# A streaming encoder layer on eight cores: the normed rows of two token blocks turned by DMA instead of TensorE

## The chip, the cores and the metric

The kernel runs on all 8 NeuronCores of one Trainium2 chip, one program on each, with other data on each core and no exchange between them. The metric is the device time of the slowest core, in microseconds (us). Each core has TensorE (PE: matrix products, and transposes as products with an identity), VectorE (DVE), ScalarE (ACT), GpSimd (POOL) and SyncE (SP), and 16 DMA engines that serve the transfers that POOL, SP and ACT ask for.

## The reference, cut to what matters

One encoder layer with a retention mixer and a short-convolution mixer, a gated merge, an output projection, a LayerNorm, a gated feed-forward part (SwiGLU) and a second LayerNorm. The change touches only the passage from the first LayerNorm to the up-projection:

```python
m = jax.nn.sigmoid(gr) * r + jax.nn.sigmoid(gc) * c
h = layer_norm(DEEPNORM_ALPHA * x + m @ w_o, ln1_g, ln1_b)
a, b = jnp.split(h @ w_up, 2, axis=-1)              # 1024 -> 2 x 2816
y = layer_norm(DEEPNORM_ALPHA * h + (jax.nn.silu(a) * b) @ w_down, ln2_g, ln2_b)
```

Each core has one prompt stream of 2048 frames and four running streams of 64 frames, with a model width of 1024.

## The kernel before

**Tiles and blocks.** The 2304 tokens of a core are worked off in three token blocks, s = 0, 1, 2, of 768 tokens each. A block is six row tiles t = 0..5 of 128 tokens, and two chunks (`ci`, or `chunk(t)`): chunk 0 holds tiles 0 to 2, chunk 1 tiles 3 to 5. For each block the kernel runs the retention heads, the convolution, the merge (steps `("M", s, c, ci, name)`), the output projection (`("OUT", s, t, nh)`, two halves of 512 columns for each row tile), the up-projection (`("UP", s, j, ci, "UA"/"UB")`, j = 0..21 blocks of 128 feed-forward channels) and the down-projection (`DN`).

**One list of steps.** The generator `steps()` (line 185) writes out the order of all steps by hand. Every engine's program walks the same list and does its part of each step, waiting on semaphores where it needs another engine's result; each engine and each DMA queue is in order. In the stretch that the change touches, the list reads:

```python
yield from [gr6, gc6, O(0, 0), O(0, 1), r6, L(0), co6, O(1, 0), gr7, O(1, 1), L(1), gc7, O(2, 0), T(0), O(2, 1), r7, co7, L(2),
            O(3, 0), T(1), O(3, 1), O(4, 0), L(3), O(4, 1), T(2), ("next", s), L(4), O(5, 0), e0[0], O(5, 1), e0[1], e0[2], T(3), L(5),
            e0[3], e0[4], e0[5], T(4), e0[6], e0[7], e0[8], T(5), e0[9], e0[10], e0[11]]
```

`O(t, nh)` is an output projection. After it, DVE adds the residual and takes the row statistics. `L(t)` is the LayerNorm of row tile t on DVE: `centre` (line 1113), then `spread` (line 1116), which writes the normed rows h as bf16 into one of four 128x1024 buffers, `hb[t % 4]`, and raises `h_cast`. POOL computes the root between the two (line 1293).

**The turn.** The up-projection needs h with its channels on the partitions. Step `T(t)`, that is `("HT", s, t)`, turns tile t: PE makes eight 128x128 transposes into one PSUM bank (line 891) and ACT copies the bank into `hT` (line 1014). `hT` lies in the same memory (`R3`) as the convolution's result, which the `CO` steps read.

**Up-projection.** `e0` are the up-projection steps of chunk 0 for the first `NEARLY` = 6 row blocks j, 12 steps of eight matmuls each (line 901). They wait for tiles 0 to 2. Then come the same six j on chunk 1, which wait for tiles 3 to 5, and after that both chunks of each further j.

**The next block.** At `("next", s)` POOL asks for both chunks of the next block's x (line 1289, a transfer that casts f32 to bf16, two per block), and SP asks for the first state of the next block (line 1331). The other weights are asked for by POOL too (line 1285): the class `Plan` keeps 12 places of 512 KB (in HBM traffic, as bf16) and issues a load at the step at which a place comes free. Block 0 loads f32 weights with a cast and stores them back as bf16; blocks 1 and 2 load the bf16 copies.

**Transposes by DMA that are already there.** SP issues the turn of gated retention outputs (line 1377, 128x512 bf16 each) and, in blocks 1 and 2, of the keys (line 1364, 128x384 each).

Of the kernel before, what the change touches and what calls it, by code (L numbers as in the profile page):

```python
# [153 lines left out]
def chunk(t):  # L154
    return 0 if t < NT // 2 else 1
# [4 lines left out]
    return (1, 2, 3, 4) if s == 0 else tuple(range(NT))  # L160


NEARLY = 6


TURNS = [(s, h, t) for s in range(NST) for h in range(H) for t in by_dma(s)]
# [18 lines left out]
def steps():  # L185

    yield ("init",)
    for ci in range(2):
        for w in "KQ":
            yield ("QK", 0, 0, w, ci, 0)  # L190
            yield ("QK", 0, 0, w, ci, 1)
            yield ("rope", 0, 0, w, ci)
    for kh in range(2):
        for t in range(NT):
            yield ("V0", kh, t)
    for s in range(NST):
        yield ("G", s, 0, 0)
        yield ("KT", s, 0, 0)
        yield ("S", s, 0, 0)
        yield ("cast", s, 0, 0)  # L200
        if s > 0:
            yield ("ldSs", s, 1)
        conv = [("CV", s, c, ci, j) for c in range(8) for ci in range(2) for j in "XCB"]
        if s > 0:
            conv[1:6] = [conv[3], conv[1], conv[2], conv[4], conv[5]]
        prev = None
        for h in range(H):
            if h + 1 < H:
                qk = [("QK", s, h + 1, w, ci, hf) for ci in range(2) for w in "KQ" for hf in range(2)]
                v = [("V", s, h + 1, t) for t in range(NT)]  # L210
                fill = [qk[0:2], qk[2:4], qk[4:6] + v[0:1], v[1:3], qk[6:8] + v[3:4], v[4:6]]
            else:
                fill = [conv[3 * t:3 * t + 3] for t in range(NT)]
            for t in range(NT):
                n1 = (h, t + 1) if t + 1 < NT else (h + 1, 0) if h + 1 < H else None
                later = []
                if n1:
                    yield ("G", s, *n1)
                    yield ("KT", s, *n1)
                yield fill[t][0]  # L220
                later += after(fill[t][0])
                yield ("O", s, h, t)
                if prev:
                    yield ("OT", s, *prev)
                if n1 and (kind(s, n1[1]) == 1 or n1[1] == first_prompt(s)):
                    yield ("cast", s, *n1)
                yield fill[t][1]
                later += after(fill[t][1])
                if n1:
                    yield ("S", s, *n1)  # L230
                yield ("U", s, h, t)
                yield ("gated", s, h, t)
                yield from later
                for u in fill[t][2:]:
                    yield u
                    yield from after(u)
                prev = (h, t)
        conv = conv[3 * NT:]
        if s + 1 < NST:
            yield ("ldcs", s + 1, 0)  # L240
            yield ("ldcs", s + 1, 1)
        for i, u in enumerate(conv):
            if i == 2:
                yield ("OT", s, *prev)
                yield ("ldln", s, 0)
            yield u
            yield from after(u)
        for t in range(4):
            yield ("ldx", s, t)
        for c in range(6):  # L250
            for ci in range(2):
                for name in ("GR", "GC", "R", "CO"):
                    yield ("M", s, c, ci, name)
        for c in (6, 7):
            for name in ("GR", "GC", "R", "CO"):
                yield ("M", s, c, 0, name)
        gr6, gc6, r6, co6, gr7, gc7, r7, co7 = [("M", s, c, 1, name) for c in (6, 7) for name in ("GR", "GC", "R", "CO")]
        e0 = [("UP", s, j, 0, name) for j in range(NEARLY) for name in ("UA", "UB")]

        def O(t, nh):  # L260
            return ("OUT", s, t, nh)

        def L(t):
            return ("lnb", s, t)

        def T(t):
            return ("HT", s, t)
        yield from [gr6, gc6, O(0, 0), O(0, 1), r6, L(0), co6, O(1, 0), gr7, O(1, 1), L(1), gc7, O(2, 0), T(0), O(2, 1), r7, co7, L(2),
                    O(3, 0), T(1), O(3, 1), O(4, 0), L(3), O(4, 1), T(2), ("next", s), L(4), O(5, 0), e0[0], O(5, 1), e0[1], e0[2], T(3), L(5),
                    e0[3], e0[4], e0[5], T(4), e0[6], e0[7], e0[8], T(5), e0[9], e0[10], e0[11]]  # L270
        for j in range(NEARLY):
            yield ("UP", s, j, 1, "UA")
            yield ("UP", s, j, 1, "UB")
            yield ("ln1", s, j)
        yield ("ldln", s, 1)
        for j in range(NEARLY, NJ):
            for ci in range(2):
                yield ("UP", s, j, ci, "UA")
                yield ("UP", s, j, ci, "UB")
        for t in range(NT):  # L280
            yield ("DN", s, t, 0)
        if s + 1 < NST:
            qk = [("QK", s + 1, 0, w, ci, hf) for ci in range(2) for w in "KQ" for hf in range(2)]
            done = 0
            for t in range(NT):
                yield ("DN", s, t, 1)
                if t > 0:
                    yield ("fin", s, t - 1)
                upto = -(-len(qk) * (t + 1) // NT)
                for u in qk[done:upto]:  # L290
                    yield u
                    yield from after(u)
                done = upto
            yield ("fin", s, NT - 1)
            for t in range(NT):
                yield ("V", s + 1, 0, t)
        else:
            for t in range(NT - 1):
                yield ("DN", s, t, 1)
                if t < NT - 2:  # L300
                    yield ("fin", s, t)
            yield ("DL", 0)
            yield ("fin", s, NT - 2)
            yield ("DL", 1)
            yield ("end",)
# [11 lines left out]
class Plan:  # L317
# [72 lines left out]
    def visit(self, st):  # L390
# [17 lines left out]
        elif k in "VG":  # L408
            self.take(st)
            self.give(st)  # L410
            return [(a[0], (k, a[1], 0)), (a[0], (k, a[1], 1))]
        elif k == "KT" and a[0] > 0:
            pass
        elif k in ("KT", "S", "HT") or k == "OT" and a[2] not in by_dma(a[0]):
            self.take(st)
# [105 lines left out]
def build_program(cdec):  # L521
# [43 lines left out]
    with es:  # L565
# [116 lines left out]
        ln_in = landing("ln")  # L682
        id_in, vec_in, mask_in, wc_in, halo_in = [landing(n) for n in ("id", "vec", "mask", "wc", "halo")]
        turned = [landing(f"turned{i}") for i in range(8)]
        k_turned = [[landing(f"k_turned{ci}{hf}") for hf in range(2)] for ci in range(2)]
        y_out = [landing(f"y{t}") for t in range(NT)]
        yl_out = [landing(f"yl{q}") for q in range(2)]
# [41 lines left out]
        def two_tiles_before(s, h, t):  # L729
            n = (s * H + h) * NT + t - 2  # L730
            return n // (H * NT), n // NT % H, n % NT

        def rs(s, h, t):

# [8 lines left out]
        def tensor_program(pe):  # L743
# [10 lines left out]
            for st in order:  # L754
# [121 lines left out]
                elif k == "OUT":  # L876
# [6 lines left out]
                            pe.wait_ge(*merged.ev((s, 4 * kh + i, chunk(t))))  # L883
                            mm = pe.do.matmul(ps[:, :], mT(4 * kh + i, t * 128, t * 128 + 128), wk(i), start=(kh == 0 and i == 0), stop=(kh == 1 and i == 3))  # L884
                    mm.then_inc(full[plan.bank[st]], 1)
                elif k == "HT":
                    _, s, t = st
                    pe.wait_ge(*h_cast.ev((s, t)))
                    ps = bank(st)[:].bitcast(BF16)
# [3 lines left out]
                elif k == "UP":  # L893
                    _, s, j, ci, name = st
                    for t in range(3 * ci, 3 * ci + 3):
                        pe.wait_ge(*taken(("HT", s, t)))
                    pe.wait_ge(*loaded(s, (name, j // 2)))
                    wk = wv(s, (name, j // 2), 8)
                    ps = bank(st)
# [20 lines left out]
        def scalar_program(act):  # L920
# [9 lines left out]
            for st in order:  # L930
# [77 lines left out]
                elif k == "M" and st[4] in ("GR", "GC"):  # L1008
                    act.wait_ge(*made(st))
                    act.do.activation(out=into_scratch(st), in_=P[plan.bank[st]][:, 0:CW], func=AF.Sigmoid).then_inc(free[plan.bank[st]], 1)  # L1010
                elif k == "HT":
                    _, s, t = st
                    act.wait_ge(*made(st))
                    act.do.activation(out=hT((0, 8), t * 128, t * 128 + 128), in_=P[plan.bank[st]][:].bitcast(BF16).rearrange("p (a b) -> p a b", a=8),
                                      func=AF.Copy).then_inc(free[plan.bank[st]], 1)
                elif k == "UP" and st[4] == "UA":
                    act.wait_ge(*made(st))
                    act.do.activation(out=into_scratch(st), in_=P[plan.bank[st]][:, 0:CW], func=AF.Silu).then_inc(free[plan.bank[st]], 1)  # L1018

        def vector_program(dve):  # L1020
# [97 lines left out]
            for st in order:  # L1118
# [85 lines left out]
                elif k == "lnb":  # L1204
# [4 lines left out]
                    centre(t, c + 12, 0, 1024, hh(t)).then_inc(*h_full.up((s, t, "centred")))  # L1209
                    dve.wait_ge(*h_full.ev((s, t, "centred")))  # L1210
                    dve.wait_ge(*rooted.ev((1, s, t)))
                    spread(t, c + 14, 0, 1024, hb[t % 4](0)).then_inc(*h_cast.up((s, t)))
                elif k == "ln1":
                    _, s, t = st
# [110 lines left out]
        def sync_program(sp):  # L1325
# [14 lines left out]
            for st in order:  # L1340
# [16 lines left out]
                elif k == "rope" and st[1] > 0 and st[3] == "K":  # L1357
# [4 lines left out]
                    sp.wait_ge(*roped.ev((s, h, "K", ci)))  # L1362
                    for hf in range(2):
                        sp.do.dma_start_transpose(out=kd_half[hf][:, 3 * ci:3 * ci + 3], in_=kT[h % 2](hf, ci * CW, ci * CW + CW)).then_inc(*k_turned[ci][hf].up((s, h)))
                elif k == "ldSs":
                    sp.wait_ge(*made(("DN", st[1] - 1, NT - 1, 1)))
                    load_state(st[1], st[2])
# [29 lines left out]
                elif k == "ldln":  # L1397
# [2 lines left out]
                        for g in [g for g in TURNS if g[0] == s][-8:]:  # L1400
                            sp.wait_ge(*turned[og_slot(*g)].ev(g))
                    else:
                        sp.wait_ge(*h_full.ev((s, NEARLY - 1)))
                    load_norm(s, i)
                elif k == "ldx":
                    _, s, t = st
# [74 lines left out]
```

## Time and profile before

| | |
|---|---|
| device time, three runs | 1591.55, 1599.91, 1906.95 us; median 1599.91 us |
| the profiled execution | 1583.77 us |
| span of its slowest core (core 2), first to last instruction | 1582.5 us |
| spans of the eight cores | 1579.0 to 1582.5 us |
| PE busy | 1550.3 us, 98% |
| DVE, ACT, POOL busy | 822.4, 422.0, 257.5 us |
| DMA | 258.29 MB, mean 163 GB/s |

All views are of core 2, and times in them count from the start of its span. The turns of block 1 lie at about 867 to 898 us, those of block 2 at about 1384 to 1414 us. In a timeline row the first number is the start, the second the duration, and x the number of instructions merged into the row. Matmuls are pipelined, so a row's duration includes the modelled tail of its last matmul; the cost of a group of matmuls on PE is read from its start to the start of the next row.

### The profile page before, as it was taken

Reading aid. Unit: us, or ns where it says so; the run is one execution under the profiler, and the core shown is the slowest. Engines: PE = TensorE matmul, PEld = TensorE weight load, DVE = VectorE, ACT = ScalarE, POOL = GpSimd, SP = SyncE. Lnnn points to the kernel's source line nnn. Section 1 sums busy time; section 2 is a strip of 40 time slices with the busy share of each in tenths; the row PEclk is TensorE's granted clock in tenths of the full one; section 3 lists DMA queues with packets and bytes.
Section 4 is the critical chain, followed back from the end, with each engine's and each line's share of the span. In section 5 each row is a group of like instructions: output and inputs, shape, how many; then the busy total and the mean of one; then the engine's idle time right before and its main releaser. Section 6 shows DMA issues by size and latency. Waiting matters only on the chain.

```text
span 1582.5 us, 26769 instructions; the slowest of 8 cores (1579.0 to 1582.5 us)
## 1 busy us (share of the span) xinstructions
PE 1550.3 (98%) x8875; PEld 854.9 (54%) x8958; DVE 822.4 (52%) x1528; ACT 422.0 (27%) x841; POOL 257.5 (16%) x468
## 2 busy tenths in 40 slices
PE   5999999999999999999999999999999999999997
PEld 2555566655664444455665566444445566556654
DVE  3566672256322766678324732276667842473226
ACT  1555511112110055552111211004555211121100
POOL 1122210111010222221101210022222110121101
PEclk9999999999999999999999999999999999999999
DMA  9999799999999986557313643168756642234312
GB/s 190 188 193 206 160 234 233 221 228 218 202 219 233 212 253 166 144 146 222 107 68 113 180 147 107 54 130 260 182 150 153 179 145 83 103 112 160 107 41 80
DMA packets 122324, 258.29 MB, mean 163 GB/s; under 512 B 56400, under 2 KB 58064, under 8 KB 122192
## 3 DMA queue, kind: packets, MB, share of 16 engines
q0 software_dynamic: 40752, 149.70, 42.0%
q1 hardware_dynamic: 80864, 105.83, 23.3%
q8 instruction: 77, 1.26, 0.3%
q10 hardware_dynamic: 576, 1.05, 0.3%
q14 instruction: 55, 0.45, 0.1%
HBM read 237.88 MB, written 65.58 MB: 192 GB/s over the span
## 4 chain that ended last, share of the span: by engine, by line
PE 93%; DMA 4%; DVE 1%; issue 1%; POOL 1%; DVEq 0%; ACTq 0%; POOLq 0%; SPq 0%
PE P L901 21%; PE P L789 15%; PE P L850 12%; PE P L873 12%; PE P L910 9%; PE P L768 8%; PE P L862 8%; PE P L884 3%; PE P L841 2%; PE P L823 2%; DMA sb_xres<-xp 2%; DMA sb_xT<-xT 1%; PE P L813 1%; DMA sb_W<-wb 1%; PE P L778 1%
## 5 line engine op out<-in xcount | busy, mean ns | idle before, releaser
L901 PE MATMUL P<-sb_R,sb_W 128*128 128x384 bf16 x2112 | 346.0, 326 | 1.7 <-DVE sb_RA L1200 1.6
L901 PEld LDWEIGHTS P<-sb_R,sb_W 128*128 128x128 bf16 x2112 | 205.7, 98 | 138.7 <-issue 3.2
L789 PE MATMUL P<-sb_W,sb_xT 128*128 128x512 bf16 x1080 | 251.0, 379 | 1.6
L850 PE MATMUL P<-sb_xT,sb_W 128*128 128x384 bf16 x1152 | 195.8, 326 | 0.0
L789 PEld LDWEIGHTS P<-sb_W,sb_xT 128*128 128x128 bf16 x1104 | 107.0, 98 | 128.2 <-issue 2.8
L1285 POOL DMA_DIRECT2D sb_W<-w x174 | 95.6, 551 | 452.5 <-PE P L901 188.2
L768 PE MATMUL P<-sb_xT,sb_W 128*128 128x384 bf16 x768 | 143.5, 333 | 16.9 <-ACT sb_xT L937 11.5
L1190 DVE TENSOR_TENSOR sb_scr<-P,sb_scr 128x384 f32<-128x384 f32 x96 | 53.5, 557 | 196.5 <-PE P L862 165.0
L850 PEld LDWEIGHTS P<-sb_xT,sb_W 128*128 128x128 bf16 x1152 | 111.8, 98 | 79.1 <-issue 1.7
L1018 ACT ACTIVATE sb_scr<-P 128x384 f32<-128x384 f32 x132 | 64.7, 490 | 265.5 <-PE P L901 265.4
L873 PE MATMUL P<-sb_xT,sb_W 128*128 128x384 bf16 x768 | 133.2, 326 | 0.0
L862 PE MATMUL P<-sb_RA,sb_W 128*128 128x384 bf16 x768 | 132.7, 326 | 0.0
L1010 ACT ACTIVATE sb_scr<-P 128x384 f32<-128x384 f32 x96 | 46.7, 490 | 268.1 <-DVE sb_mT L1194 216.1
L768 PEld LDWEIGHTS P<-sb_xT,sb_W 128*128 128x128 bf16 x768 | 74.3, 99 | 76.8 <-issue 25.7
L1285 POOL DMA_DIRECT2D sb_W<-wb x104 | 57.0, 552 | 327.4 <-DMA w<-sb_W 182.6
L873 PEld LDWEIGHTS P<-sb_xT,sb_W 128*128 128x128 bf16 x768 | 75.0, 98 | 50.4
L862 PEld LDWEIGHTS P<-sb_RA,sb_W 128*128 128x128 bf16 x768 | 75.0, 98 | 50.4
L1133 DVE TENSOR_TENSOR sb_sTm<-P,sb_maskt 128x128 bf16<-128x128 f32 x72 | 20.9, 290 | 155.7 <-PE P L805 155.7
L942 ACT ACTIVATE sb_hset<-P 128x512 bf16<-128x512 f32 x72 | 42.8, 594 | 201.5 <-PE P L789 177.8
L993 ACT ACTIVATE sb_Sbf<-sb_St 128x512 bf16<-128x512 f32 x104 | 63.8, 630 | 82.0 <-DVE sb_St L1156 75.8
L1224 DVE TENSOR_TENSOR sb_mT<-P,sb_scr 128x384 bf16<-128x384 f32 x48 | 26.8, 558 | 98.0 <-PE P L901 98.0
L1156 DVE SCALAR_TENSOR_TENSOR sb_St<-sb_St,P 128x512 f32<-128x512 f32 x120 | 77.0, 683 | 0.3 <-issue 0.3
(103 smaller groups left out, 1714.4 us busy)
## 6 DMA issues: line engine op xcount, KB each, us to landing
sb_W<-w POOLq DMA_DIRECT2D x174, 512.0 KB, 5.3
sb_W<-wb POOLq DMA_DIRECT2D x104, 512.0 KB, 17.9
w<-sb_W SPq DMA_DIRECT2D x87, 512.0 KB, 29.0
sb_xres<-xp SPq DMA_DIRECT2D x16, 512.0 KB, 13.6
sb_xres<-sret SPq DMA_DIRECT2D x16, 512.0 KB, 6.3
ss_o<-sb_xres SPq DMA_DIRECT2D x16, 512.0 KB, 3.9
yp<-sb_RA SPq DMA_DIRECT2D x15, 512.0 KB, 4.7
sb_lnp<-lnp SPq DMA_DIRECT2D x12, 512.0 KB, 7.9
```

The lines of the kernel that those rows point to most:

```text
L768: mm = pe.do.matmul(ps[:, 0:CW], wk(kc, hf * 128, hf * 128 + 128), xT[ci](kc), start=(kc == 0), stop=(kc == 7))
L789: mm = pe.do.matmul(ps[:, :], xT[chunk(t)](4 * kh + i, *xcols(t)), wk(i), start=(kh == 0 and i == 0), stop=(kh == 1 and i == 3))
L850: mm = pe.do.matmul(ps[:, 0:CW], wk(kc, c % 2 * 128, c % 2 * 128 + 128), xT[ci](kc), start=(kc == 0), stop=(kc == 7))
L862: mm = pe.do.matmul(ps[:, 0:CW], wk(i, c % 2 * 128, c % 2 * 128 + 128), goT[ci](8 * kh + i), start=(kh == 0 and i == 0), stop=(kh == 1 and ...
L873: mm = pe.do.matmul(ps[:, 0:CW], wk(kc, c % 2 * 128, c % 2 * 128 + 128), cvT(kc, ci * CW, ci * CW + CW) if name == "CO" else xT[ci](kc), s ...
L901: mm = pe.do.matmul(ps[:, 0:CW], wk(kc, j % 2 * 128, j % 2 * 128 + 128), hT(kc, ci * CW, ci * CW + CW), start=(kc == 0), stop=(kc == 7))
L910: mm = pe.do.matmul(ps[:, :], zT[j](0, t * 128, t * 128 + 128), wv(s, key, 4)(row), start=(i == 0), stop=(i == NJ - 1))
L993: act.do.activation(out=Sbf(a + hf), in_=St(2 * h + hf), func=AF.Copy).then_inc(*state_cast.up((s, h, t + 1)))
L1018: act.do.activation(out=into_scratch(st), in_=P[plan.bank[st]][:, 0:CW], func=AF.Silu).then_inc(free[plan.bank[st]], 1)
L1156: dve.do.scalar_tensor_tensor(out=St(a), in0=St(a), scalar=float(cdec[0, h]), in1=P[plan.bank[g]][:, :], op0=ALU.mult, op1=ALU.add).then_i ...
L1190: dve.do.tensor_tensor(out=one, in0=P[plan.bank[st]][:, 0:CW], in1=one, op=ALU.mult).then_inc(free[plan.bank[st]], 1)
L1285: pool.do.dma_start(out=View(WR, place * 4096, 1, 2048, BF16)(0), in_=source[BLK[key]]).then_inc(*w_in[place].up((s, key)))
```

## The change

In blocks 1 and 2 the turn of h is no longer made by PE and ACT. SP issues one DMA transpose per row tile (128x1024 bf16), twelve in all, after `h_cast` and after the last `CO` matmul of that chunk; the up-projection waits for the new semaphores `h_turned`. `Plan` gives these steps no PSUM bank. `spread` waits, for tiles 4 and 5, until the tile that last used its buffer is turned. The number of row blocks worked on chunk 0 first becomes 8 for blocks 1 and 2 (6 in block 0). In block 1, `next` moves from before `L(4)` to behind the first up-projection of chunk 1 (j = 0) in the list. Block 0 is as before.

```diff
-NEARLY = 6
+def nearly(s):
+    return 6 if s == 0 else 8
...
-        e0 = [("UP", s, j, 0, name) for j in range(NEARLY) for name in ("UA", "UB")]
+        e0 = [("UP", s, j, 0, name) for j in range(nearly(s)) for name in ("UA", "UB")]
...
-                    O(3, 0), T(1), O(3, 1), O(4, 0), L(3), O(4, 1), T(2), ("next", s), L(4), O(5, 0), e0[0], O(5, 1), e0[1], e0[2], T(3), L(5),
-                    e0[3], e0[4], e0[5], T(4), e0[6], e0[7], e0[8], T(5), e0[9], e0[10], e0[11]]
-        for j in range(NEARLY):
+                    O(3, 0), T(1), O(3, 1), O(4, 0), L(3), O(4, 1), T(2), ("next" if s == 0 else "none", s), L(4), O(5, 0), e0[0], O(5, 1), e0[1], e0[2], T(3), L(5),
+                    e0[3], e0[4], e0[5], T(4), e0[6], e0[7], e0[8], T(5), e0[9], e0[10], e0[11], *e0[12:]]
+        for j in range(nearly(s)):
             yield ("UP", s, j, 1, "UA")
             yield ("UP", s, j, 1, "UB")
-            yield ("ln1", s, j)
+            if j < NT:
+                yield ("ln1", s, j)
+            if j == 0 and s > 0:
+                yield ("next", s)
...
-        elif k == "KT" and a[0] > 0:
+        elif k in ("KT", "HT") and a[0] > 0:
             pass
...
+        h_turned = [landing(f"h_turned{t}") for t in range(NT)]
...
+        def h_ready(s, t):
+            return h_turned[t].ev(s) if s > 0 else taken(("HT", s, t))
...
-                elif k == "HT":
+                elif k == "HT" and st[1] == 0:
...
-                        pe.wait_ge(*taken(("HT", s, t)))
+                        pe.wait_ge(*h_ready(s, t))
...
                     dve.wait_ge(*rooted.ev((1, s, t)))
+                    if s > 0 and t > 3:
+                        dve.wait_ge(*h_turned[t - 4].ev(s))
                     spread(t, c + 14, 0, 1024, hb[t % 4](0)).then_inc(*h_cast.up((s, t)))
...
+                elif k == "HT" and st[1] > 0:
+                    _, s, t = st
+                    sp.wait_ge(*h_cast.ev((s, t)))
+                    sp.wait_ge(*made(("M", s, 7, chunk(t), "CO")))
+                    sp.do.dma_start_transpose(out=hT((0, 8), t * 128, t * 128 + 128), in_=hb[t % 4](0)).then_inc(*h_turned[t].up(s))
...
-                        sp.wait_ge(*h_full.ev((s, NEARLY - 1)))
+                        sp.wait_ge(*h_full.ev((s, NT - 1)))
```

## Rows read from the trace of the kernel before

**Rows 1.** The page: busy time, share of the span and instructions of each engine.
```profile
PE 1550.3 (98%) x8875; PEld 854.9 (54%) x8958; DVE 822.4 (52%) x1528; ACT 422.0 (27%) x841; POOL 257.5 (16%) x468
```
**Rows 2.** Waits of PE: for whom, us in total, times, longest.
```profile
PE P L901 <- DVE sb_RA L1200: 1.6, 1, 1.6
```
**Rows 3.** Timeline of PE in block 1: start, us, engine, line, tiles, count.
```profile
880.85 0.61 PE L891 MATMUL P<-sb_idb,sb_Sbf 128*128 128x128 bf16 x8
881.29 1.89 PE L884 MATMUL P<-sb_W,sb_mT 128*128 128x512 bf16 x7
883.09 1.46 PE L901 MATMUL P<-sb_R,sb_W 128*128 128x384 bf16 x8
884.38 1.89 PE L884 MATMUL P<-sb_W,sb_mT 128*128 128x512 bf16 x8
886.11 2.76 PE L901 MATMUL P<-sb_R,sb_W 128*128 128x384 bf16 x16
```
**Rows 4.** The chain that ended last, block 1's up-projection: start, us, count.
```profile
898.01 102.70 PE P L901 x632
```
**Rows 5.** Timeline of block 1, the other engines; brackets: idle before, and releaser.
```profile
873.62 1.64 POOL L1285 DMA_DIRECT2D sb_W<-w  x3
876.21 1.28 DVE L1116 SCALAR_TENSOR_TENSOR sb_Sbf<-sb_RA,sb_stat,sb_lnp 128x1024 bf16<-128x1024 f32 x1 [0.18 <-DVE sb_RA L1113]
888.53 1.11 POOL L1289 DMA_DIRECT2D sb_xT<-xT  x2
...
893.98 1.11 POOL L1285 DMA_DIRECT2D sb_W<-w  x2
895.26 1.28 DVE L1116 SCALAR_TENSOR_TENSOR sb_gg<-sb_RA,sb_stat,sb_lnp 128x1024 bf16<-128x1024 f32 x1 [0.18 <-DVE sb_RA L1113]
896.46 1.48 DVE L1224 TENSOR_TENSOR sb_hset<-P,sb_scr 128x384 bf16<-128x384 f32 x3
```
**Rows 6.** Timeline of the same places in block 2.
```profile
1390.03 1.64 POOL L1285 DMA_DIRECT2D sb_W<-w  x3
1392.62 1.28 DVE L1116 SCALAR_TENSOR_TENSOR sb_Sbf<-sb_RA,sb_stat,sb_lnp 128x1024 bf16<-128x1024 f32 x1 [0.18 <-DVE sb_RA L1113]
1399.42 1.46 PE L901 MATMUL P<-sb_R,sb_W 128*128 128x384 bf16 x8
1411.67 1.28 DVE L1116 SCALAR_TENSOR_TENSOR sb_gg<-sb_RA,sb_stat,sb_lnp 128x1024 bf16<-128x1024 f32 x1 [0.18 <-DVE sb_RA L1113]
```
**Rows 7.** Lines 1364 and 1377: SP's issue in ns (min/median/max); the latter's landing.
```profile
L1364 SPq DMA_TRANSPOSE sb_kd<-sb_hset x32: 1178/1263/1687, 522.2 to 1187.2; - x32
...
L1377 SPq DMA_TRANSPOSE sb_RA<-sb_lnp x64: 1188/1221/11417, 56.9 to 1237.5; - x64
DMA to landing us min/median/max: 2.4/4.7/36.3
```
**Rows 8.** DMA queue, 656 to 659 us, transposes alone: packets, MB, share of 16 engines.
```profile
q1 hardware_dynamic: 1267, 0.31, 50.6%
```
**Rows 9.** DMA queue, 876.5 to 881 us: bf16 weight loads.
```profile
q0 software_dynamic: 416, 1.51, 83.4%
```
**Rows 10.** DMA queue, 890.9 to 901.2 us: block 2's x.
```profile
q0 software_dynamic: 264, 1.52, 100.1%
```
**Rows 11.** DMA queues, 188.9 to 203.5 us: f32 weight loads, two transposes of 128x512.
```profile
q0 software_dynamic: 621, 2.28, 97.5%
q1 hardware_dynamic: 380, 0.10, 5.5%
...
sb_RA<-sb_lnp SPq DMA_TRANSPOSE x2, 16.3
```
**Rows 12.** Windows: length, PE, PEld, DVE, ACT, POOL busy (count), PEclk, DMA share, GB/s.
```profile
22.00:24.00 2.00, 0.38 (x3) 0.00 (x0) 1.90 (x5) 0.00 (x0) 0.00 (x0) 1.00 0.95 144
...
25.00:30.00 5.00, 5.00 (x22) 2.59 (x21) 0.00 (x0) 0.00 (x0) 0.42 (x1) 0.66 0.99 191
...
26.00:27.00 1.00, 1.00 (x5) 0.50 (x4) 0.00 (x0) 0.00 (x0) 0.00 (x0) 0.50 1.05 195
```

More of the change, by code:

```diff
@@ L268, in steps @@
         yield from [gr6, gc6, O(0, 0), O(0, 1), r6, L(0), co6, O(1, 0), gr7, O(1, 1), L(1), gc7, O(2, 0), T(0), O(2, 1), r7, co7, L(2),
-                    O(3, 0), T(1), O(3, 1), O(4, 0), L(3), O(4, 1), T(2), ("next", s), L(4), O(5, 0), e0[0], O(5, 1), e0[1], e0[2], T(3), L(5),
-                    e0[3], e0[4], e0[5], T(4), e0[6], e0[7], e0[8], T(5), e0[9], e0[10], e0[11]]
-        for j in range(NEARLY):
+                    O(3, 0), T(1), O(3, 1), O(4, 0), L(3), O(4, 1), T(2), ("next" if s == 0 else "none", s), L(4), O(5, 0), e0[0], O(5, 1), e0[1], e0[2], T(3), L(5),
+                    e0[3], e0[4], e0[5], T(4), e0[6], e0[7], e0[8], T(5), e0[9], e0[10], e0[11], *e0[12:]]
+        for j in range(nearly(s)):
             yield ("UP", s, j, 1, "UA")
             yield ("UP", s, j, 1, "UB")
-            yield ("ln1", s, j)
+            if j < NT:
+                yield ("ln1", s, j)
+            if j == 0 and s > 0:
+                yield ("next", s)
         yield ("ldln", s, 1)
-        for j in range(NEARLY, NJ):
+        for j in range(nearly(s), NJ):
             for ci in range(2):
@@ L1010, in scalar_program @@
                     act.do.activation(out=into_scratch(st), in_=P[plan.bank[st]][:, 0:CW], func=AF.Sigmoid).then_inc(free[plan.bank[st]], 1)
-                elif k == "HT":
+                elif k == "HT" and st[1] == 0:
                     _, s, t = st
```

## The prediction

> **What bounds the kernel now.** I read the page first: PE is busy 98% of the span, with DVE at 52% and ACT at 27% [rows 1]. Then the waits of PE: in the three blocks' passage from the output projection to the up-projection one wait shows, 1.6 us [rows 2]. Then PE's timeline in block 1: every matmul group there starts where the last one ended, with no idle time in brackets [rows 3]. So PE's stream of columns is the bound. PE work taken out shortens the kernel by what it held, and a wait put into PE lengthens it by all of it. The question is whether the transposes land before PE wants them.
>
> **PE work removed.** Eight transposes of a tile start at 880.85 and the next group at 881.29: 0.44 us [rows 3]. Blocks 1 and 2 have 12 such tiles: 12 x 0.44 = 5.3 us. All of it comes off the path, since PE does not wait there. The 12 copies on ACT (line 1014) go too; ACT is not on the path, so they count zero.
>
> **What an up-projection step costs.** 632 matmuls in 102.70 us [rows 4] are 79 steps of eight, 1.30 us each. The change adds none of them; it only puts four steps of chunk 0 ahead of chunk 1, which gives tiles 3 to 5 another 4 x 1.30 = 5.2 us.
>
> **PSUM and DVE.** Eight banks turn in order, and without the HT steps a bank comes round in fewer us. The tightest is the bank of the second UB product: DVE empties three such banks in the row at 896.46, the first by about 896.9 [rows 5]; its bank is wanted again eight steps later, at about 882.5 + 1.73 + 11 x 1.30 = 898.5. It fits by 1.6 us, so zero; DVE's continuous chain covers it. DVE's new wait, tiles 4 and 5 on the turn of tiles 0 and 1, also costs zero: those turns are asked for some 20 us earlier. If it did bind, the last spreads and the UB products behind them in DVE's queue would be late, and PE would run out of banks.
>
> **The first turn that PE waits for, tile 2.** DVE ends its spread at 876.21 + 1.28 = 877.5 [rows 5]; one HT step less ahead of it makes 877.05. PE wants it at the first up-projection, 883.09 less three HT steps: 881.75 [rows 3]. That leaves 4.7 us.
>
> A 128x512 turn takes 1.22 us on SP's queue and 2.4 us in all at best [rows 7]. Alone, its packets (256 bytes each: 0.31 MB in 1267) occupy an engine 0.506 x 3 us x 16 / 1267 = 0.019 us each [rows 8]; 512 of them are 32 per engine, 0.6 us. So about 1.2 us lie before the data and 0.6 us behind it. The new turn is twice as wide, 64 packets per engine, 1.2 us of data. The trace has no turn of that width; whether SP takes 1.2 or 2.4 us to issue it is open, and I take 1.2, since the 384-wide turn of the keys costs 1.26 us and the 512-wide one 1.22 [rows 7], so the time does not follow width.
>
> Three weight loads are asked for at 873.62 [rows 5] and fill the engines until about 880.7: 416 packets, 0.144 us each [rows 9]. If the engines serve the two queues in turn, packet by packet, then at 878.2 some 16 weight packets per engine are left. They hold the turn until 881.0; its other 48 packets take 0.9 us, and with 0.6 us behind them it lands at 882.5. PE waits 0.8 us. In block 2 the times are alike: loads at 1390.03, spread ended at 1393.9, first step at 1399.42 [rows 6]; another 0.8 us. Bounds per block: 0 (a quiet queue: 3.0 us in all), 2.0 (issue of 2.4 us).
>
> **The last turn, tile 5.** Its spread ends at 895.26 + 1.28, less 0.44: 896.1 [rows 5]; data from 897.3. PE wants it at the first step on chunk 1: 881.75 + 0.8 + 16 x 1.30 + 1.73 (the output product from 884.38 to 886.11 [rows 3]) = 905.1.
>
> Here the moved `next` decides. In the list it stands later, but POOL waits for nothing between its loads at `O(5, 1)` and `next`: the merge products that guard x are long made, and no weight place comes free in `e0`. So POOL asks for x right behind the two loads of 893.98 [rows 5], at 895.1 instead of 888.53: 6.6 us later than before, and 1 us ahead of tile 5's turn. x takes 890.9 to 901.2 now, 10.3 us at full DMA share, with 264 packets, 16.5 per engine at 0.62 us [rows 10]. In the new order the two weight loads run from 896.4 (2.4 us behind their issue, as x's data follow theirs) to 898.7, and x from there to 909.0. With one packet of the turn for one of POOL's, only about 26 of the turn's 64 get through before x is done, at 909.5 with them. The remaining 38 take 0.7 us, and it lands at 910.8. PE waits 910.8 - 905.1 = 5.7 us.
>
> That the turns come last against POOL's queue is what block 0 shows: two 128x512 turns (32 packets per engine) took 16.3 us while 621 packets of f32 loads passed them, 380 of theirs for these [rows 11]. Bounds: 0 (landing in 4.7 us, the median of all [rows 7]), 7.5 (x done later by its mixing with loads). Tiles 3 and 4 are asked for earlier in the same queue and land before tile 5. Block 2 has no x: its turn, from 1411.67 + 1.28 - 0.44 on [rows 6], meets two loads only, lands near 1417, and PE wants it near 1421.4. Zero.
>
> SP's share of `next` (two state loads) moves behind tile 5's turn, out of tile 2's way; block 2 needs neither state nor x for over 100 us, the length of the up-projection [rows 4]. Behind the waiting SP nothing else is queued that block 1 needs early. In block 2 nothing follows SP's turns until the second LayerNorm's parameters, wanted a whole up-projection later.
>
> **The clock.** After a stretch in which PE worked 0.38 of 2 us, the granted clock fell to 0.50, the 1.2 GHz level, and was 0.66 in the mean over 25 to 30 us: (1 - 0.66) x 5 = 1.7 us lost [rows 12]. A stop of 5.7 us should pay that once; one of 0.8 us not.
>
> **The sum.** -5.3 (products) + 2 x 0.8 (tile 2) + 5.7 (tile 5, block 1) + 1.7 (clock) = +3.7 us. Against the profiled execution, 1583.8 us: 1587.5 us. The three runs without a profile stand higher: 1591.6 and 1599.9 us, with a third far above them, so that the median is the 1599.9. With the mean of the two, about 1596, the sum would give 1599; with the lower 1595. I take 1595.
>
> **Two rules of the Trainium skill beside this.** [Rows 11] show 0.6 packets of a turn for each of POOL's. The Trainium skill, DMA: Bandwidth & Descriptors (Queues, rings and completion order), says an engine takes its queues in turn, a whole packet each, and that a packet commonly holds 9 to 17 descriptors; if a turn's 256-byte pieces went out so, 64 would need some five turns, tile 5 would land near 902, and the sum would be -5.3. The 16.3 us of [rows 11] speak against that. The same skill, Advanced Engine Details and Errata (X-Bar Transpose (TRN2)), says transposes are as fast as other DMAs; alone the trace agrees in the main (0.31 MB in half of 3 us), under load it doesn't.
>
> **Rivals.**
> - *Hidden anyway.* A queue of SP's gets several pieces for each one of POOL's, or x's slow packets leave the engine free for others. For it: the 4.7 us median under bf16 loads [rows 7]. Against: [rows 11]. No wait at tile 5, 0 to 0.8 at tile 2: 1583.8 - 5.3 = 1578.5 on the profiled execution, 1587 on my scale.
> - *The x load covers only part.* The turn gets more than one packet per x packet, and PE waits 1 to 3 us without losing its clock: net -3 to 0, 1581 to 1584, or 1589 to 1592.
> - *Slower: tile 2 is the bound.* If the 128x1024 turn takes as under f32 loads, 16.3 us [rows 11], it lands at 893.4 in block 1 and alike in block 2: 11.7 us of wait and 1.7 of clock each, 26.8 - 5.3 = +21.5; tile 5's wait then falls away. 1605, or 1613 on my scale. It becomes over 2% slower (31.7 us) only from 16.8 us of wait per block, a landing time of 21.5 us. Against it: only bf16 loads run there, and turns among such loads took 4.7 us.
> - *The change doesn't do what it says* in one part: x asked for later is the case above.
>
> **How the numbers follow.** Forecast 0.50; hidden 0.30; part 0.12; tile 2 the bound 0.08, of which 0.03 beyond 2%. The predicted time is the forecast's. The range reaches from the hidden case on the lower scale, less 4 us of scatter between runs, to the tile 2 case: 1581 to 1612. The forecast's own is 1588 to 1605. A measurement of this kernel tells about 2% (32 us) from no change, and all cases but the last's tail lie within it; 0.01 is left for a faster kernel, which nothing here can bring, since the removed work is 0.3%.
>
> **What would show it.** Right: no L891 on PE after block 0; PE idle before L901 at the start of chunk 1 in block 1, 4 to 7 us, released by the DMA into `sb_R`, and under 2.5 us at the first L901 of blocks 1 and 2; x's issue within 1.5 us of the weight loads after `O(5, 1)`; tile 5's turn 13 to 16 us to landing in block 1 and under 6 in block 2; a granted clock near 0.5 for a few us behind the long wait. Wrong: no wait of PE on these transfers at all, or one at tile 2 larger than at tile 5, or waits of PE for PSUM banks.

## The result and the profile after

The changed kernel takes 1600.33 us in the median of 20 runs (lowest 1594.64), the kernel before 1595.39 us in the median of its 20 runs, the three shown above among them. In some executions of either kernel the cores of one die run at a lower clock and the time is up to 20% longer; the ratios here and below leave these out. The ratio is 1.0038 with a 95% interval of 1.002 to 1.0055: slower by 6 us, between 3 and 9. The profiled execution has a span of 1597.4 us on its slowest core, core 7 (before: 1582.5 us on core 2); the eight cores lie between 1584.0 and 1597.4 us, wider apart than before. A part of that spread is not the change's (below), so the stretches that the change touches are compared one by one.

The page of the changed kernel, engines first:

```profile
PE 1555.0 (97%) x8862; PEld 852.3 (53%) x8862; DVE 822.5 (51%) x1528; ACT 410.0 (26%) x829; POOL 257.7 (16%) x468
```

Against [rows 1], ACT has lost twelve instructions and 12 us, the copies, and PE 96 transposes: PEld counts 8862 weight loads against 8958, while some of PE's own records are missing from the page of before. PE's busy time has not fallen all the same; it holds matmuls at half clock too, and the two pages are of different cores. The waits of PE on core 7 (who, for whom, us in total, times, longest) say why; [rows 2] had 1.6 us there:

```profile
PE P L780 <- ACT sb_xT L949: 14.1, 3, 9.3
PE P L801 <- issue: 7.2, 1, 7.2
PE P L913 <- DMA sb_R<-sb_gg: 4.4, 1, 4.4
PE P L790 <- DVE sb_scr L1052: 4.0, 1, 4.0
PE P L780 <- DMA sb_xT<-xT: 1.9, 1, 1.9
PE P L913 <- DMA sb_R<-sb_Sbf: 1.4, 2, 0.9
PE P L896 <- DVE sb_mT L1206: 0.5, 2, 0.2
```

L913 is the up-projection, now on line 913. It waits once for `sb_gg`, the buffer of tile 5, and once in each block for `sb_Sbf`, that of tile 2. The rows on L780, L801 and L790 lie in the first 130 us, where the program is unchanged. The last row is new: the output product of tile 3 waits 0.2 us per block for DVE's merge.

PE's timeline in block 1 (start, us, engine, line, count; in brackets the idle time before it and what ended it), beside [rows 3]:

```profile
885.83 7.28 PE L896 MATMUL P<-sb_W,sb_mT 128*128 128x512 bf16 x33 [0.23 <-DVE sb_mT L1206]
893.58 1.46 PE L913 MATMUL P<-sb_R,sb_W 128*128 128x384 bf16 x8 [0.47 <-DMA sb_R<-sb_Sbf]
894.88 1.89 PE L896 MATMUL P<-sb_W,sb_mT 128*128 128x512 bf16 x8
896.60 19.66 PE L913 MATMUL P<-sb_R,sb_W 128*128 128x384 bf16 x120
920.66 14.51 PE L913 MATMUL P<-sb_R,sb_W 128*128 128x384 bf16 x72 [4.39 <-DMA sb_R<-sb_gg]
```

And the two queues, in the place of [rows 5]:

```profile
888.42 8.79 SPq L1383 DMA_TRANSPOSE sb_R<-sb_Sbf  x2
...
904.91 1.11 POOL L1299 DMA_DIRECT2D sb_W<-w  x2
906.00 1.06 POOL L1303 DMA_DIRECT2D sb_xT<-xT  x2
...
907.61 1.64 SPq L1383 DMA_TRANSPOSE sb_R<-sb_gg  x1
```

POOL asks for x at 906.00, right behind the two weight loads and 1.6 us before SP asks for tile 5's turn at 907.61. The issues and landings of line 1383, the new turns (ns on SP, first the minimum; then us to landing):

```profile
L1383 SPq DMA_TRANSPOSE sb_R<-sb_Sbf x4: 1217/1218/1221, 888.4 to 1417.7; - x4
...
DMA to landing us min/median/max: 3.1/4.8/12.8
```

SP takes 1.2 us for twice the width of [rows 7]. The quickest lands in 3.1 us, and tile 5's of block 1 in 12.8 (16.0 on core 5, the longest of the eight). With no load beside them but one small packet of another queue, the 1056 packets of tile 3's turn pass in about two microseconds (897 to 899.5 us):

```profile
q1 hardware_dynamic: 1056, 0.26, 80.6%
q14 instruction: 1, 0.01, 1.3%
```

What happens in between stands in the DMA queues from 912 to 917 us:

```profile
q0 software_dynamic: 179, 1.00, 97.5%
q1 hardware_dynamic: 174, 0.04, 6.5%
```

x holds the engines with 97.5%, and of the turn's packets 174 pass beside 179 of POOL's: one for one, in five whole microseconds. And the clock behind the wait (length, busy times, granted clock, DMA share, GB/s):

```profile
920.00:926.00 6.00, 5.34 (x17) 2.49 (x18) 0.00 (x0) 0.49 (x1) 0.00 (x0) 0.50 0.42 151
926.00:928.00 2.00, 2.00 (x13) 1.19 (x12) 1.75 (x2) 0.48 (x1) 0.09 (x1) 0.98 0.00 0
```

PE worked 5.34 us at 0.50, its 1.2 GHz level, which loses 2.7 us.

**The stretches of all kernels.** Taken from PE's timeline on every core: the time from the first output product to the first up-projection matmul (A), and from there to the first down-projection matmul (B), medians of the eight cores, in us. "Sum" is blocks 1 and 2 together against the kernel before, from unrounded medians, so that it can differ by 0.2 from what the rounded columns give. The ratio and its interval are of timed runs against the kernel before.

| kernel | block 1 A | block 1 B | block 2 A | block 2 B | sum | ratio |
|---|---|---|---|---|---|---|
| before | 30.9 | 117.5 | 30.9 | 117.5 | 0 | 1 |
| changed | 30.6 | 124.0 | 31.2 | 116.1 | +5.2 | 1.0038 (1.002 to 1.0055) |
| x behind tile 5's turn | 30.7 | 116.1 | 30.8 | 116.1 | -3.0 | 0.9965 (0.9944 to 0.9987) |
| next in its old place | 30.1 | 121.5 | 30.4 | 116.1 | +1.5 | 1.0011 (0.9993 to 1.0029) |
| ten row blocks first | 30.3 | 117.5 | 31.0 | 116.1 | -1.8 | 0.9971 (0.9953 to 0.9988) |
| turn by DMA in block 2 only | 30.9 | 117.5 | 29.8 | 116.1 | -2.4 | 0.9982 (0.996 to 1.0003) |
| order only, turns on PE | 30.9 | 117.5 | 30.9 | 117.5 | 0 | 1.0021 (0.999 to 1.0052) |
| x behind the turn, and O(5, 1) first | 31.5 | 114.4 | 31.5 | 114.4 | -4.9 | 0.9952 (0.9924 to 0.998) |
| six row blocks first | 30.1 | 130.3 | 30.4 | 117.4 | +11.6 | 1.0055 (1.0023 to 1.0087) |
| x and three loads behind turns | 29.8 | 116.1 | 29.8 | 116.1 | -4.9 | 0.9966 (0.9936 to 0.9996) |

From block 1's down-projection to block 2's first output product 368.0 us pass in every kernel, on every core. What the start, block 0 and its down-projection add differs from core to core and from run to run.

### The profile page after: what moved, and what is told of

Its sections match the earlier page's. It is cut to its first block, busy times and chain, and to the rows that moved or that the text cites. A ratio compares the mean times of both kernels' runs of the same rounds, so it can differ in the third digit from the quotient of the medians.

```text
span 1597.4 us, 26656 instructions; the slowest of 8 cores (1584.0 to 1597.4 us)
## 1 busy us (share of the span) xinstructions
PE 1555.0 (97%) x8862; PEld 852.3 (53%) x8862; DVE 822.5 (51%) x1528; ACT 410.0 (26%) x829; POOL 257.7 (16%) x468
## 4 chain that ended last, share of the span: by engine, by line
PE 92%; DMA 3%; DVE 2%; issue 1%; POOL 0%; DVEq 0%; ACTq 0%; POOLq 0%; SPq 0%
PE P L913 20%; PE P L801 15%; PE P L862 12%; PE P L885 12%; PE P L922 9%; PE P L874 8%; PE P L780 7%; PE P L896 3%; PE P L853 2%; PE P L835 2%; DMA sb_cst<-cs 1%; PE P L825 1%; DMA sb_R<-sb_gg 1%; DMA sb_W<-wb 1%; PE P L790 1%
## 5 line engine op out<-in xcount | busy, mean ns | idle before, releaser
L913 PE MATMUL P<-sb_R,sb_W 128*128 128x384 bf16 x2112 | 347.5, 328 | 5.8 <-DMA sb_R<-sb_gg 4.4
L913 PEld LDWEIGHTS P<-sb_R,sb_W 128*128 128x128 bf16 x2112 | 207.1, 98 | 145.1 <-issue 10.2
L801 PE MATMUL P<-sb_W,sb_xT 128*128 128x512 bf16 x1104 | 254.3, 380 | 7.2 <-issue 7.2
L801 PEld LDWEIGHTS P<-sb_W,sb_xT 128*128 128x128 bf16 x1104 | 107.2, 98 | 135.7 <-issue 10.8
L780 PE MATMUL P<-sb_xT,sb_W 128*128 128x384 bf16 x768 | 143.3, 332 | 16.5 <-ACT sb_xT L949 14.1
L780 PEld LDWEIGHTS P<-sb_xT,sb_W 128*128 128x128 bf16 x768 | 74.4, 99 | 76.0 <-issue 24.5
```

What stands on the lines that cost most here:

```text
L780: mm = pe.do.matmul(ps[:, 0:CW], wk(kc, hf * 128, hf * 128 + 128), xT[ci](kc), start=(kc == 0), stop=(kc == 7))
L801: mm = pe.do.matmul(ps[:, :], xT[chunk(t)](4 * kh + i, *xcols(t)), wk(i), start=(kh == 0 and i == 0), stop=(kh == 1 and i == 3))
L913: mm = pe.do.matmul(ps[:, 0:CW], wk(kc, j % 2 * 128, j % 2 * 128 + 128), hT(kc, ci * CW, ci * CW + CW), start=(kc == 0), stop=(kc == 7))
```

## The experiments

**1. x behind tile 5's turn.** The theory: PE waits in block 1 because x, asked for first, takes turns with tile 5's packets. The rivals: a turn of this width is slow by itself, or the weight loads hold it.

```diff
                 elif k == "next" and st[1] + 1 < NST:
+                    if st[1] > 0:
+                        pool.wait_ge(*h_turned[NT - 1].ev(st[1]))
                     for ci in range(2):
```

> The changed kernel, with POOL in block 1 asking for block 2's x only when tile 5's turn has landed. Theory (x ahead of the turn in the engines' alternation is what PE waits for): PE's wait at the first up-projection step of chunk 1 in block 1, 3.7 to 7.0 us over the cores, goes to zero, with the half-clock stretch behind it (3.4 to 6.8 us long, 1.7 to 3.4 us lost); tile 5's turn lands in about 5 us instead of 12 to 16. Block 1's up-projection takes 116.2 us instead of 124.0. Against the kernel before: -5.3 (products) + about 1.5 (tile 2, both blocks) = -3 to -4 us, a ratio of 0.997 to 0.999; against the changed kernel 8 us less. Rival A (a turn of 128x1024 is slow by itself, whatever runs beside it): the wait stays above 3 us, ratio 1.003. Rival B (the wait is that of the weight loads just before): the wait is halved.

Ratio 0.9965, and the stretch B of block 1 is 116.1 us instead of 124.0. The waits of PE on core 7 of this kernel have no row for `sb_gg` any more; what is left of L913 is tile 2:

```profile
PE P L922 <- DMA sb_W<-wb: 3.9, 2, 2.9
PE P L913 <- DMA sb_R<-sb_Sbf: 3.3, 2, 1.7
```

and POOL now stands waiting for the turn before it asks for x:

```profile
902.11 1.22 SPq L1385 DMA_TRANSPOSE sb_R<-sb_gg  x1
...
908.22 1.07 POOL L1303 DMA_DIRECT2D sb_xT<-xT  x2 [7.71 <-DMA sb_R<-sb_gg]
```

From 902.11 to 908.22 is 6.1 us; the turn landed within it, instead of in 12.8, with the weight loads of 899.40 still ahead of it. Both rivals fall: neither the width nor those loads make PE wait. x is asked for 19 us after the first up-projection step instead of 12, and nobody misses it. One wait turned the change from a loss of 0.4% to a gain of 0.35%.

**2. next in its old place.** Here x is asked for ahead of four weight loads.

```diff
-O(4, 1), T(2), ("next" if s == 0 else "none", s), L(4)
+O(4, 1), T(2), ("next", s), L(4)
...
-            if j == 0 and s > 0:
-                yield ("next", s)
```

> The changed kernel with block 1's next in its old place, so that x is asked for 6.6 us earlier, ahead of four weight loads, and SP's two state loads stand ahead of tiles 3 to 5. Theory: x holds the engines from about 2.4 us after its issue for 10.3 us and the four weight loads behind it for 5 us more; tile 5's turn meets the end of x (about 6 packets per engine) and then the loads, and lands some 11 us after its issue, 918 to 919 on the changed kernel's time scale against 916.3 at which PE wants it: a wait of 1 to 4 us instead of 4.4, ratio 1.000 to 1.003. Rival (what counts is only that x is later or earlier as a whole, as the change's order assumes): the wait grows beyond that of the changed kernel, ratio above 1.005.

Ratio 1.0011. PE's wait at chunk 1 of block 1 was 2.9 to 6.4 us over the cores, longer than the 1 to 4 expected, and the clock fell on all of them. On core 5:

```profile
894.62 1.11 POOL L1301 DMA_DIRECT2D sb_xT<-xT  x2
895.71 1.08 POOL L1297 DMA_DIRECT2D sb_W<-w  x2
896.18 2.09 SPq L1381 DMA_TRANSPOSE sb_R<-sb_og  x1
...
900.13 1.11 POOL L1297 DMA_DIRECT2D sb_W<-w  x2
...
902.84 9.40 SPq L1381 DMA_TRANSPOSE sb_R<-sb_gg  x1
...
916.69 8.56 PE L911 MATMUL P<-sb_R,sb_W 128*128 128x384 bf16 x38 [4.79 <-DMA sb_R<-sb_gg]
...
sb_R<-sb_og SPq DMA_TRANSPOSE x1, 19.3
```

x is 8 us ahead of the turn, and the turn still takes over 13 us, for behind x stand four loads. The last row is tile 4's turn (`sb_og`), which the expectation left out: asked for at 896.18, it too is caught by x and lands 19.3 us later, at 915.5, and tile 5's turn stands behind it in SP's queue and lands 1 us after it. So the move made by the change was worth a little less than nothing: stretch B of block 1 is 2.5 us shorter with x early. What costs is x or its followers being in POOL's queue at all when the turn is asked for.

**3. Ten row blocks first.**

```diff
-    return 6 if s == 0 else 8
+    return 6 if s == 0 else 10
```

> The changed kernel with ten row blocks on chunk 0 first instead of eight, in blocks 1 and 2: 5.2 us more work ahead of the wait, nothing else moved. Theory: the wait of 3.7 to 7.0 us shrinks to 0 to 1.8 us and the half clock behind it is gone or short; ratio 0.997 to 0.999. Rival (ten held pairs of weight blocks of the twelve places delay the next loads): PE waits for a weight load after the tenth block, ratio 1.00 or above.

Ratio 0.9971. PE's wait for tile 5 was 0 to 3.0 us over the cores, and the granted clock fell behind none of them (in the second experiment it had fallen behind waits of 2.9 us, so the length of the wait alone does not decide it), and no wait on a weight load appeared in blocks 1 and 2. 5.2 us of products ahead of the wait shortened stretch B by 6.5 us: the wait's part and the half clock's. The wait of up to 3.0 us is more than the 1.8 expected.

**4. The turn by DMA in block 2 only.** The conditions `s > 0` of the change become `s > 1`, so that block 1 has PE's turns, six row blocks first and the old `next`.

```diff
-        elif k in ("KT", "HT") and a[0] > 0:
+        elif k == "KT" and a[0] > 0 or k == "HT" and a[0] > 1:
...
-                elif k == "HT" and st[1] > 0:
+                elif k == "HT" and st[1] > 1:
```

> The turn by DMA in block 2 alone; blocks 0 and 1 as in the kernel before, next too. Block 2 has no x to load. Theory: its passage and up-projection take 116.2 instead of 117.5 us from the first up-projection on, and 31.2 instead of 30.9 before: -1.0 us in all, ratio 0.999 to 1.000. It also says whether the 3 to 9 us that three cores of the changed kernel's profile lost in block 0, where nothing was changed, come from the change: by my theory they don't and appear here as seldom as in the kernel before.

Ratio 0.9982 (0.996 to 1.0003), and block 2 alone gains 2.4 us, not 1.0: seven of eight cores do not wait for tile 2 there. The DMA queues around tile 2's turn in block 2, on core 1 of this kernel (1390 to 1396 us) and of the first experiment's (1392 to 1400 us), where block 2's program is the same:

```profile
q0 software_dynamic: 414, 1.50, 64.3%
q1 hardware_dynamic: 1056, 0.26, 24.6%
...
sb_R<-sb_Sbf SPq DMA_TRANSPOSE x1, 4.2
```

```profile
q0 software_dynamic: 322, 1.12, 48.4%
q1 hardware_dynamic: 1056, 0.26, 43.6%
q8 instruction: 1, 0.02, 1.7%
...
sb_R<-sb_Sbf SPq DMA_TRANSPOSE x1, 6.1
```

A weight packet held an engine 0.643 x 6 x 16 / 414 = 0.149 us here and 0.484 x 8 x 16 / 322 = 0.192 us there. With quick loads the turn lands in 4.2 us, with slow ones in 6.1; why the loads differ in speed is open.

The second view has one more row, and over all cores it tells more than the loads' speed: a single packet of 0.02 MB on a queue that the profile names `instruction`. In this kernel no such packet falls into tile 2's turn in block 2 on any core; in every other kernel with the loads beside the turn one does in block 2 on all eight. Over the seven kernels with those loads, the 74 turns of tile 2 with such a packet during them landed in 4.6 to 6.4 us (median 5.1), the 30 without in 3.9 to 6.3 (median 4.3). The eighth experiment's kernel shows it without weight loads, in block 1 on core 6 (882.95 to 887.2 us) and on core 0 (875.74 to 878.8 us):

```profile
q1 hardware_dynamic: 1056, 0.26, 75.3%
q8 instruction: 1, 0.02, 1.4%
...
sb_R<-sb_Sbf SPq DMA_TRANSPOSE x1, 4.2
```

```profile
q1 hardware_dynamic: 1056, 0.26, 44.7%
...
sb_R<-sb_Sbf SPq DMA_TRANSPOSE x1, 3.0
```

The same 1056 packets held an engine 0.753 x 4.25 x 16 / 1056 = 0.048 us each with it and 0.447 x 3.06 x 16 / 1056 = 0.021 without. This is what the traces have side by side; no experiment isolates it, and why one packet on one engine would slow the whole turn is open.

As to block 0: its extra microseconds appear in this kernel too (core 7 with 6.2 us of "issue" on L801, core 0 with waits of L903 and L896), and in the next one, where no turn was moved. The profile of the kernel before is a single execution without them. The timed ratios of the first and this kernel lie at or under what blocks 1 and 2 explain, which speaks against a lasting cost in block 0; their intervals still leave room for one of 1 to 3 us.

**5. The order alone.** Eight row blocks and the later `next` stay, the turns are PE's and ACT's again.

```diff
-        elif k in ("KT", "HT") and a[0] > 0:
+        elif k == "KT" and a[0] > 0:
...
-            return h_turned[t].ev(s) if s > 0 else taken(("HT", s, t))
+            return taken(("HT", s, t))
...
-                elif k == "HT" and st[1] == 0:
+                elif k == "HT":
```

> The changed order alone: eight row blocks on chunk 0 first and block 1's next behind the first step of chunk 1, while PE and ACT make the turns as in the kernel before. Theory (the order costs nothing by itself; only the transfer that PE waits for can be held by x): PE waits nowhere in blocks 1 and 2, the stretches from first output projection to down-projection are as before (30.9 and 117.5 us), ratio 1.000, within 0.002. Rival (the order itself costs, through banks, DVE or late x): ratio 1.003 or more with a wait of PE on DVE or on the x load at block 2's start.

The stretches are those of the kernel before to the last digit, and no PE wait for a transfer shows in blocks 1 and 2. The timed ratio, 1.0021, has an interval (0.999 to 1.0052) that holds 1; it is somewhat above the 0.002 that the theory named, and the stretches give no cause for it. The order costs nothing by itself, and gives nothing.

**6. x behind the turn, and both products of tile 5 first.** The gate of the first experiment, and for blocks 1 and 2:

```diff
-L(4), O(5, 0), e0[0], O(5, 1), e0[1], e0[2]
+L(4), O(5, 0), *([e0[0], O(5, 1)] if s == 0 else [O(5, 1), e0[0]]), e0[1], e0[2]
```

> x asked for only when tile 5's turn has landed, and in blocks 1 and 2 both output products of tile 5 ahead of the first up-projection step, 1.73 us more work ahead of tile 2's turn. Theory: the waits for tile 2 (0.5 to 2.0 us per block and core with x held back) shrink to 0 to 0.3 us; from the first output projection to the first up-projection step 31.3 us then holds one product more (1.7 us), and the up-projection stretch one less (114.4 us): together 1 to 2 us less than with the gate alone, a ratio of 0.995 to 0.997 against the kernel before. Rival (PE then waits for DVE or a bank instead): the same time as with the gate alone, 0.9965.

Ratio 0.9952, and A and B are 31.5 and 114.4 us in both blocks. All that is left of PE's waits in blocks 1 and 2 is DVE's merge:

```profile
PE P L896 <- DVE sb_mT L1206: 0.5, 2, 0.2
```

From the product of tile 5 to the up-projection PE does not stop (core 4, timeline of PE):

```profile
879.77 8.15 PE L896 MATMUL P<-sb_W,sb_mT 128*128 128x512 bf16 x37
887.75 37.54 PE L913 MATMUL P<-sb_R,sb_W 128*128 128x384 bf16 x230
```

The sum, -4.9 us, is the 5.3 us of transposes less two waits of 0.2. The ratio is the lowest of the kernels run, below 1 with its whole interval; the intervals of experiments 1, 3 and 8 overlap with it.

**7. Six row blocks first.**

```diff
-    return 6 if s == 0 else 8
+    return 6
```

> The changed kernel with six row blocks on chunk 0 first, as before the change: 5.2 us less work ahead of the wait. Theory: tile 5's turn in block 1 lands at the same time, so PE's wait there grows by 5.2 us, to 9 to 12 us, the half clock staying one stretch; in block 2 a small wait (0 to 1 us) appears, since the turn there lands 4.5 us ahead of its time with eight. Ratio 1.006 to 1.009. Rival (the turn's landing shifts with PE's progress): the wait stays at 4 to 7 us, ratio 1.004.

Ratio 1.0055, just under the 1.006 to 1.009 that was expected; its interval reaches to 1.0087. PE's longest wait for tile 5 was 10.2 to 12.5 us over the cores, so the turn lands when it lands and PE pays what is missing, as the theory has it. Stretch B of block 1 grew by 6.3 us over the changed kernel, and block 2 lost 1.3 us, with waits for tile 5 of 0.6 to 2.0 us where 0 to 1 was expected. Another part of the expectation missed: the half clock lasts longer than in the changed kernel. On core 0 (windows: length, PE and PEld busy, DVE, ACT, POOL busy, granted clock, DMA share, GB/s):

```profile
905.00:910.00 5.00, 0.00 (x0) 0.00 (x0) 0.00 (x0) 0.00 (x0) 0.00 (x0) 0.68 0.95 166
910.00:915.00 5.00, 0.41 (x2) 0.28 (x3) 0.00 (x0) 0.00 (x0) 0.00 (x0) 0.50 1.07 240
915.00:920.00 5.00, 5.00 (x18) 2.23 (x17) 0.03 (x1) 0.49 (x1) 0.00 (x0) 0.50 0.29 105
```

Most of it falls into the wait itself, where it costs nothing; the work behind it, 5.4 us at 0.50, loses 2.7 us, as after the short wait.

**8. Three weight loads behind tile 2's turn.** The gate of the first experiment, and:

```diff
             def load_weights(step):
+                if step[0] == "M" and step[1] > 0 and step[2:4] == (7, 1) and step[4] in ("R", "CO"):
+                    pool.wait_ge(*h_turned[2].ev(step[1]))
```

> As the kernel with x behind tile 5's turn, and POOL also holds the three weight loads after the last merge products of blocks 1 and 2 until tile 2's turn has landed. Theory (these loads take turns with tile 2's packets and make its landing 5 us instead of the 3.0 us of a quiet queue): tile 2's turn lands in about 3.1 us, and the waits of 0.5 to 2.0 us for it go to zero in both blocks; 1 to 2 us less than with the gate alone, unless the held loads come too late for the fifth to seventh row block (they are wanted some 9 us after the first step, and take 5) or POOL's root of tile 3, queued behind the wait, holds DVE. Rival (the width alone makes the turn late): the waits stay.

No core waits for a turn any more in either block, and A is 29.8 us on all but two cores with 29.6. On core 5 the turn of tile 2 is asked for at 889.82, and POOL goes on at 893.43:

```profile
889.82 9.15 SPq L1387 DMA_TRANSPOSE sb_R<-sb_Sbf  x2
...
893.43 1.63 POOL L1301 DMA_DIRECT2D sb_W<-w  x3 [7.34 <-DMA sb_R<-sb_Sbf]
...
894.35 1.46 PE L913 MATMUL P<-sb_R,sb_W 128*128 128x384 bf16 x8
```

So the width did not make tile 2 late. With the loads gone the turn lands in 3.0 to 3.1 us on 14 of the 16 counts (eight cores, two blocks); the other two, 3.3 and 4.2 us, are those with a packet of the `instruction` queue during the turn. The sum of the stretches is the same -4.9 us as with more cover in the sixth experiment; the timed ratio of 0.9966 has the sixth's 0.9952 well in its interval.

## Why the prediction was right or wrong

**The step that failed is the last one of the sum.** The sum said +3.7 us, slower. The prediction then set 1595 us against a median before of 1599.9 us, because it added the sum to the lower of two runs, 1591.6 ("with the lower 1595. I take 1595"), and not to the 1599.9 that it would be compared with. Its number therefore forecast a gain of 5 us while its argument forecast a loss, and the kernel became 6 us slower. On the median shown the sum gives 1603.6; on the median of 20 runs, 1595.4, it gives 1599.1, against the measured 1600.3. The range, 1581 to 1612, holds the measured time, but its ends do not follow from the cases named for them: the hidden case on the lower scale less 4 us is 1574.5, and the tile 2 case is 1613.

**PE work removed, 5.3 us.** Right: with every wait gone, experiments 6 and 8 keep 4.9 of it, and the missing 0.2 us per block are a wait for DVE's merge, which the sum had at nothing. It comes in the first output product of tile 3, whose last matmul needs the last merged chunk; tile 0's transposes had stood ahead of it and given DVE 0.44 us more. It is small, but it is the case of a cover taken away with the work.

**Tile 2, 0.8 us per block.** Half of the mechanism was right: the three weight loads hold the turn (experiment 8). Against the 29.8 us of stretch A without a wait for the turn, the changed kernel's 30.6 and 31.2 us are a cost of 0.8 us in block 1 and 1.4 in block 2, so the term was 0.6 us too small in block 2. That it fits in block 1 is partly luck: the loads alone landed the turn in 4.0 to 4.9 us (block 2 of experiment 4), less than the 5.4 us forecast (877.05 to 882.5), and an `instruction` packet, of which the sum knew nothing, went with most of the later landings.

**Tile 5, 5.7 us in block 1, none in block 2.** Right, and in the main in its mechanism too: POOL asked for x 1.1 us behind the weight loads, 1.6 us ahead of SP's turn; the packets went one for one (174 beside 179); the turn took 12.3 to 16.0 us over the cores where 14.7 was forecast; PE waited 3.7 to 7.0 us, median 5.2. Two sizes inside it were off: the turn's first packet came 3.8 to 4.7 us after its issue instead of 1.2, and a packet of POOL's held an engine for 0.975 x 5 x 16 / 179 = 0.44 us on core 7 instead of 0.62. That `next` comes later in the list but leaves x ahead of the turn is what made the change a loss, and experiment 1 shows it.

**The clock, 1.7 us.** Undersized in the main. PE lost 2.7 us on core 7 (5.34 us at half speed). Over the eight cores, stretch B of block 1 less that of block 2 and less the wait leaves 1.5 to 3.1 us, median 2.4. Stretch B of block 1 is up 6.5 us against the forecast -1.3 + 5.7 + 1.7 = +6.1.

**Cover of four more row blocks, 5.2 us; order and banks at zero.** Right: experiment 7 takes the cover away and the wait comes to 10.2 to 12.5 us, experiment 3 adds as much and it is 0 to 3.0; experiment 5 has the order without cost, and no wait for a bank appears anywhere.

**The two rules of the Trainium skill.** The row that decides between them and the one-for-one count is the one from 912 to 917 us. The Trainium skill, DMA: Bandwidth & Descriptors (Queues, rings and completion order), says that an engine serves its queues in turn, a whole packet each. The trace agrees, if each 256-byte piece of the turn is a packet of its own: several pieces to a packet would have shown far more than 174 beside 179. The Trainium skill, Advanced Engine Details and Errata (X-Bar Transpose (TRN2)), says that transposes are as fast as other DMAs. With no load beside them 256 KB landed in 3.1 us; beside x they took 12.8, so under load the trace does not bear it out.

The touched stretches come to +5.2 us where the sum had +3.7, and the timed difference of 3 to 9 us holds both. The difference is the merge's 0.4 us, tile 2's 0.6 in block 2, and what the clock took beyond 1.7 us, less some of the wait for tile 5. The kernel stayed within 2%, as the chances had it.

## What to carry to other kernels

A DMA that replaces compute on the critical path is priced by what stands in the other queues when it is asked for, not by its own landing time: small packets pass large ones one for one, so ask which large transfer will be in flight, and make that one wait for the small one's landing. Moving a step later in a list of steps moves its transfer no further than behind the request before it, if the queue has nothing to wait for; only a wait holds it. And a forecast of a small difference is best given on the base that it will be compared with.

## What the runs showed of the hardware that was not expected

- A DMA transpose of twice the width takes the same time on SP's queue: 1.22 us for 128x1024 as for 128x512.
- In the changed kernel on core 7 the turn of tile 5 is asked for at 907.61, and the DMA view of 909 to 911 us has a row for POOL's queue and none for SP's:

```profile
q0 software_dynamic: 172, 0.69, 110.1%
```

  Its packets pass one for one in the view of 912 to 917 us. The 1.2 us from issue to data, worked out from the quiet rows, do not hold under load: over the cores the first packet came 3.8 to 4.7 us after the issue. What adds the rest was not separated.
- The three weight loads ran at 0.149 us per packet in one kernel and 0.192 in another, with an equal program around them.
- One packet of 0.02 MB of the `instruction` queue during a transpose goes with a later landing of the whole transpose: 4.2 us instead of 3.0 with no other load in experiment 8, and a median of 5.1 instead of 4.3 beside weight loads.
